# Last output stage: prompts' partial sums ahead of the last scans, gate folds and eight final products on GpSimd, last block's roots interleaved

### Which function is being tuned?

```python
def odd_mixer(h, w_in, w_out, conv_w, conv_b, gate_w, gate_b, lam, s0):
    xb, g = jnp.split(h @ w_in, 2, axis=-1)
    xc = centred_dwconv(xb, conv_w, conv_b)
    for d in range(2):
        gates = einsum(xblk, gate_w[d]) + gate_b[d]      # per block of 128 channels
        r, i = sigmoid(gates[0]), sigmoid(gates[1])
        log_a = -RG_C * r * softplus(-lam[d])
        a = exp(log_a)
        u = sqrt(-expm1(2.0 * log_a)) * (i * xc)
        hs, h_fin = linear_recurrence(a, u, s0[:, d])    # d == 1 runs backwards
    y = (outs[0] + outs[1]) * silu(g)
    return y @ w_out, finals

xc = xc + gt_c * m_c;  xs = xs + gt_s * m_s              # gated residual
y_prompt = rmsnorm(xc, final_gain); y_sample = rmsnorm(xs, final_gain)
```

### Which lines change?

- In block 7 ScalarE takes Square and root of direction 0, then of direction 1, where it took both Squares and then both roots.
- In block 7 TensorE's matmuls of the silu path for the latent tokens, `g(7, 0)` and `g(7, 1)` (16 each), stand after the fourth and the eighth pair of gate matmuls, where they stood behind block 6's sums.
- The four prompt tiles' sums over k = 0 to 6 are issued ahead of block 7's last result; only the k = 7 matmuls wait for it.
- The eight folds of the latents' output weights move from VectorE to GpSimd, in the order 6, 7, 0 to 5, and the weights are loaded in that order.
- For tiles 16, 17, 0, 1, 4, 5, 8 and 9 the final product is split: ScalarE scales by the reciprocal root, GpSimd multiplies by the gain row.
- The turn, copy and store of the final states come later, among the output tiles.

```diff
--- before.py
+++ after.py
@@ -617,6 +617,11 @@
     def out_x(L, l, i):
         return L.xin[out_slot(l, i // 2)][:, i % 2, :]
 
+    OUT_POOL = [i for jp in OUT_PAIRS[1][0:8:2] for i in (2 * jp, 2 * jp + 1)]
+
+    def out_rows(i):
+        return sg["y_rows_pool" if i in OUT_POOL else "y_rows"]
+
     def out_turned(k):
 
         return banks[4 + k // 2].bitcast(BF16)[:, 512 * (k % 2):512 * (k % 2 + 1)]
@@ -936,15 +941,35 @@
 
         def out(p, l, L):
             tiles = OUT_TILES[l]
+
+            def seven(j):
+                i = tiles[j]
+                q.wait_ge(*sg["rg_y"].at(6))
+                for half in range(2):
+                    for k in range(7):
+                        q.wait_ge(*sg["bare"].at(l))
+                        pe.matmul(out_bank(l, i, half), lhsT=yT_all[:, k, 128 * i:128 * (i + 1)], rhs=L.woutg[1][:, k, 512 * half:512 * (half + 1)], start=k == 0, stop=False)
+
             if l == 1:
-                q.wait_ge(*sg["rg_fin"].at(7))
-                q.wait_ge(*sg["rg_taken"].at((7, 0, 2, None)))
-                pe.transpose(out=banks[4][0:32, 0:128], in_=rgfin.rearrange("p s d c -> p (s d c)"), identity=ident_f).then_inc(*sg["rg_turned"].up(0))
+                early = 2 + rg_turn("A", 6, 2) % 2
+                seven(early)
+                for j, n in ((0, 0), (1, 1), (5 - early, 2)):
+                    q.wait_ge(*sg["rg_taken"].at((7, 0, n, None)))
+                    seven(j)
             for j, i in enumerate(tiles):
                 c, deep = out_cond(i), 4 if l == 1 else 2
-                if l == 1 and j == 2:
-                    q.wait_ge(*sg["rg_last"].at(0))
+                if l == 1 and j < 4:
+                    for half in range(2):
+                        q.wait_ge(*sg["rg_y"].at((7, 0, "last")))
+                        pe.matmul(out_bank(l, i, half), lhsT=yT_all[:, 7, 128 * i:128 * (i + 1)], rhs=L.woutg[1][:, 7, 512 * half:512 * (half + 1)], start=False, stop=True).then_inc(*sg["out_mm"].up((p, i, half)))
+                    continue
+                if l == 1 and j == 7:
+                    q.wait_ge(*sg["rg_fin"].at(7))
+                    q.wait_ge(*sg["out_res"].at((p, tiles[3], 1)))
+                    pe.transpose(out=banks[7][0:32, 0:128], in_=rgfin.rearrange("p s d c -> p (s d c)"), identity=ident_f).then_inc(*sg["rg_turned"].up(0))
                 for half in range(2):
+                    if l == 1 and j == 7 and half == 1:
+                        q.wait_ge(*sg["rg_last"].at(0))
                     if j >= deep:
                         q.wait_ge(*sg["out_res"].at((p, tiles[j - deep], half)))
                     elif l == 0:
@@ -1033,12 +1058,14 @@
                         gates(c, d, i)
                         if c + 1 < 8 and 5 * d + i in (1, 3, 5, 7):
                             xb(c + 1, (5 * d + i) // 2)
+                        if c == 7 and 5 * d + i in (3, 7):
+                            g(7, d)
                 if c + 1 < 8:
                     xb(c + 1, 4)
                 if c >= 1:
                     for i in range(3):
                         add(c - 1, i)
-                for i in range(3):
+                for i in range(3) if c < 7 else (2,):
                     g(c, i)
 
         stages = dict(pre=pre, hgrn=hgrn, attn=attn, out=out, rg=rg)
@@ -1281,15 +1308,21 @@
                     X(x)
             D(51)
 
+        def unit(p, i, L):
+            q.wait_ge(*sg["rstd"].at((p, i)))
+            act.activation(out=out_x(L, 1, i), in_=out_x(L, 1, i), func=AF.Copy, scale=L.stats[:, 2 * i + 1:2 * i + 2]).then_inc(*sg["out_unit"].up((p, i)))
+
         def out(p, l, L):
-            if l == 1:
-                q.wait_ge(*sg["rg_turned"].at(0))
-                act.activation(out=L.fin[0:32, :], in_=banks[4][0:32, 0:128], func=AF.Copy).then_inc(*sg["rg_last"].up(0))
             for j, i in enumerate(OUT_TILES[l]):
+                if l == 1 and j == 6:
+                    q.wait_ge(*sg["rg_turned"].at(0))
+                    act.activation(out=L.fin[0:32, :], in_=banks[7][0:32, 0:128], func=AF.Copy).then_inc(*sg["rg_last"].up(0))
                 if l == 0 and j >= 5 and j % 4 == 1:
                     turned(p, 1, OUT_TILES[0][j - 5] // 4)
                 q.wait_ge(*sg["out_res"].at((p, i, 1)))
                 rms(p, i, out_x(L, l, i), L.junk, L.stats[:, 2 * i:2 * i + 1])
+                if l == 1 and j and OUT_TILES[1][j - 1] in OUT_POOL:
+                    unit(p, OUT_TILES[1][j - 1], L)
             if l == 0:
                 turned(p, 1, OUT_TILES[0][-1] // 4)
 
@@ -1355,10 +1388,15 @@
                         if d == 1:
                             q.wait_ge(*sg["rg_fin"].at(c - 1))
                     act.activation(out=rg_s(L, c, d), in_=L.a[(2 * c + d) % 3], func=AF.Square).then_inc(*sg["rg_a2"].up((c, d)))
-                for d in range(2):
-                    s_ = rg_s(L, c, d)
-                    q.wait_ge(*sg["rg_a2"].at((c, d)))
-                    act.activation(out=s_, in_=s_, func=AF.Sqrt, scale=-0.25, bias=0.25).then_inc(*sg["rg_s"].up((c, d)))
+                    if c == 7:
+                        root(c, d)
+                for d in range(2) if c < 7 else ():
+                    root(c, d)
+
+            def root(c, d):
+                s_ = rg_s(L, c, d)
+                q.wait_ge(*sg["rg_a2"].at((c, d)))
+                act.activation(out=s_, in_=s_, func=AF.Sqrt, scale=-0.25, bias=0.25).then_inc(*sg["rg_s"].up((c, d)))
 
             tap(0)
             for c in range(8):
@@ -1776,7 +1814,8 @@
                 q.wait_ge(*sg["rms"].at((p, i)))
                 dve.reciprocal(out=rstd, in_=ssq).then_inc(*sg["rstd"].up((p, i)))
                 q.wait_ge(*sg["rstd"].at((p, i)))
-                stt(xt, xt, rstd, L.fg, ALU.mult, ALU.mult).then_inc(*sg["y_rows"].up((p, i)))
+                if i not in OUT_POOL:
+                    stt(xt, xt, rstd, L.fg, ALU.mult, ALU.mult).then_inc(*out_rows(i).up((p, i)))
 
             def scale(i):
                 if l == 1:
@@ -1788,8 +1827,6 @@
                 gated(p, 0, 7)
             else:
                 q.wait_ge(*sg[f"gate_t{l}"].at(l))
-                for k in range(8):
-                    gated(p, 1, k)
                 q.wait_ge(*sg["fg"].at(p))
             tiles = OUT_TILES[l]
             for j, i in enumerate(tiles):
@@ -2069,7 +2106,20 @@
             q.wait_ge(*sg["rg_y"].at(6))
             load_bare(pool, 1, 4, 8)
 
-        stages = dict(pre=pre, hgrn=hgrn, attn=attn, out=nothing, rg=rg)
+        def out(p, l, L):
+            if l == 1:
+                q.wait_ge(*sg["gate_t1"].at(1))
+                for k in (6, 7, 0, 1, 2, 3, 4, 5):
+                    q.wait_ge(*out_loaded(l, k).at((l, k)))
+                    q.wait_ge(*(sg["rg_gtmm"].at((7, 1, 4, 1)) if k >= 6 else sg["rg_mul"].at((7, 0)) if k == 0 else sg["rg_scan"].at((7, 0))))
+                    pool.tensor_tensor(out=L.woutg[0][:, k, :], in0=L.raw[k], in1=L.gates[0], op=ALU.mult).then_inc(*sg["woutg"].up((p, 0, k)))
+                q.wait_ge(*sg["fg"].at(p))
+                for i in OUT_POOL:
+                    xt = out_x(L, l, i)
+                    q.wait_ge(*sg["out_unit"].at((p, i)))
+                    pool.tensor_tensor(out=xt, in0=xt, in1=L.fg, op=ALU.mult).then_inc(*out_rows(i).up((p, i)))
+
+        stages = dict(pre=pre, hgrn=hgrn, attn=attn, out=out, rg=rg)
         for p, ph in enumerate(plan):
             while p >= 1 and ph[0] != "attn" and nextw[0] < len(wuses) and (nextw[0] < 2 or wuses[nextw[0] - 2][2] < p):
                 load_w(nextw[0])
@@ -2231,16 +2281,17 @@
                 q.wait_ge(*sg["rg_y"].at((7, 1, "last")))
                 for n in (3, 4, 5):
                     load(n)
-                q.wait_ge(*sg["rg_last"].at(0))
-                sp.dma_start(out=o_rg.rearrange("s d (c p) -> (s d c) p", p=128), in_=L.fin[0:32, :]).then_inc(*sg["o_rg"].up(0, 16))
             for n, jp in enumerate(pairs):
                 if l == 1:
-                    q.wait_ge(*sg["y_rows"].at((p, 2 * jp + 1)))
+                    q.wait_ge(*out_rows(2 * jp + 1).at((p, 2 * jp + 1)))
                 else:
                     q.wait_ge(*sg["out_res"].at((p, 2 * jp + 1, 1)))
                 sp.dma_start(out=dst[256 * jp:256 * (jp + 1), :].rearrange("(j p) n -> p j n", p=128), in_=L.xin[n % depth]).then_inc(*sg[XST[n % depth]].up(("st", l, jp), 16))
                 if n + depth < 10:
                     load(n + depth)
+                if l == 1 and n == 3:
+                    q.wait_ge(*sg["rg_last"].at(0))
+                    sp.dma_start(out=o_rg.rearrange("s d (c p) -> (s d c) p", p=128), in_=L.fin[0:32, :]).then_inc(*sg["o_rg"].up(0, 16))
             for n in range(10 - depth, 10):
                 q.wait_ge(*sg[XST[n % depth]].at(("st", l, pairs[n])))
 
```

### What did one profiled run look like?

One profiled execution on the slowest core, in us unless ns is written; L12 is line 12 of the kernel. 1 busy time (PEld: TensorE's weight loads), 2 busy tenths in 40 slices (PEclk: granted clock), 3 DMA queues, 4 the chain that ended last, 5 costly groups with the idle time before them and its releaser, 6 DMA issues.

```text
span 1235.7 us, 20078 instructions; the slowest of 8 cores (1215.8 to 1235.7 us)
## 1 busy us (share of the span) xinstructions
PE 962.6 (78%) x6661; PEld 465.2 (38%) x6661; DVE 861.7 (70%) x1363; ACT 830.2 (67%) x1104; POOL 93.2 (8%) x111
## 2 busy tenths in 40 slices
PE   0349978786786998887888779967788788877697
PEld 0334434343343544444444334522333333322243
DVE  2445758887788544454454577675899999987997
ACT  4578769897687863554656544557888988899043
POOL 0100010101001241120000100010000000000000
PEclk9979988898888998998999979998899999999799
DMA  9970040404005288488220997842210220023968
GB/s 289 249 158 2 14 35 6 44 1 47 2 1 77 39 117 87 62 112 91 57 43 1 203 192 254 269 98 21 22 18 5 22 22 5 1 34 47 334 224 298
DMA packets 113283, 111.28 MB, mean 90 GB/s; under 512 B 69216, under 2 KB 90912, under 8 KB 112672
## 3 DMA queue, kind: packets, MB, share of 16 engines
q0 software_dynamic: 79392, 28.84, 22.0%
q1 hardware_dynamic: 33792, 81.16, 20.8%
HBM read 114.68 MB, written 24.15 MB: 112 GB/s over the span
## 4 chain that ended last, share of the span: by engine, by line
PE 45%; DVE 15%; ACT 15%; issue 11%; DMA 10%; POOL 1%; SPq 1%; DVEq 1%; ACTq 0%; POOLq 0%
PE psum L650 12%; PE psum L961 9%; PE psum L842 9%; DVE phase L1403 7%; DVE phase L1395 5%; DMA phase<-w_mod 4%; DMA persist<-w_in_e 3%; PE psum L1001 3%; DMA phase<-xall 2%; PE psum L1010 2%; ACT phase L1361 2%; PE psum L702 1%; ACT phase L1357 1%; PE psum L922 1%; DVE phase L1406 1%
## 5 line engine op out<-in xcount | busy, mean ns | idle before, releaser
L650 PE MATMUL psum<-persist 128*128 128x512 bf16 x1280 | 316.8, 398 | 80.4 <-ACT phase L1344 25.7
L650 PEld LDWEIGHTS psum<-persist 128*128 128x128 bf16 x1280 | 124.6, 101 | 251.6 <-issue 130.8
L1395 DVE TENSOR_TENSOR phase<-psum,phase 128x512 f32<-128x512 f32 (+4 forms) x200 | 135.3, 696 | 113.7 <-ACT phase L1268 59.2
L842 PE MATMUL psum<-persist 128*128 128x512 bf16 x608 | 149.7, 395 | 16.0 <-DVE phase L1399 5.9
L961 PE MATMUL psum<-phase,persist 128*128 128x512 bf16 x640 | 145.0, 385 | 2.4 <-DVE phase L1395 2.3
L1403 DVE SCALAR_TENSOR_TENSOR phase<-psum,persist,phase 128x256 bf16<-128x256 f32 (+5 forms) x151 | 122.5, 846 | 15.7 <-PE psum L650 7.8
L1057 ACT ACTIVATE phase<-phase 128x1024 bf16<-128x1024 f32 x60 | 63.2, 1054 | 86.9 <-DVE phase L1395 76.8
L1403 DVE SCALAR_TENSOR_TENSOR phase<-phase 128x512 bf16<-128x512 f32 (+3 forms) x84 | 97.2, 1184 | 30.4 <-ACT phase L1336 18.4
L1395 DVE TENSOR_TENSOR phase<-phase 128x256 bf16<-128x256 bf16 (+10 forms) x162 | 95.5, 620 | 20.4 <-ACT phase L1361 16.1
L1250 ACT ACTIVATE phase<-phase 128x768 bf16<-128x768 f32 (+1 forms) x64 | 50.2, 789 | 87.9 <-DVE phase L1395 83.4
L961 PEld LDWEIGHTS psum<-phase,persist 128*128 128x128 bf16 x640 | 62.5, 99 | 76.6 <-issue 8.4
(11 more groups left out here) (153 smaller groups left out, 1432.0 us busy)
## 6 DMA issues: line engine op xcount, KB each, us to landing
phase<-xall SPq DMA_DIRECT2D x20, 1024.0 KB, 13.5
xres<-phase SPq DMA_DIRECT2D x10, 1024.0 KB, 8.8
phase<-xres SPq DMA_DIRECT2D x10, 1024.0 KB, 14.9
y_all<-phase SPq DMA_DIRECT2D x10, 1024.0 KB, 8.6
phase<-w_mod SPq DMA_DIRECT2D x8, 1024.0 KB, 17.2
persist<-w_in_e POOLq DMA_DIRECT2D x32, 256.0 KB, 8.7
phase<-pm SPq DMA_DIRECT2D x4, 1280.0 KB, 7.1
persist<-w_mod POOLq DMA_DIRECT2D x10, 512.0 KB, 11.4
```

Source lines behind the costliest of these rows:

```text
L650: ins = pe.matmul(out, lhsT=w[:, k, c0:c0 + n], rhs=rhs_of(k), start=k == 0, stop=k == 7)
L842: ins = pe.matmul(bk, lhsT=w[:, k, c0:c0 + 128], rhs=hT_all[:, k, t0:t0 + 512], start=k == 0, stop=k == 7)
L1395: return dve.tensor_tensor(out=out, in0=in0, in1=in1, op=op)
```

### How long did it take before?

| What | us |
|---|---|
| Time, median of three runs | 1230.1 |
| The profiled execution's own time | 1237.15 |
| Its span on the slowest core (core 5) | 1235.7 |
| Spans of the eight cores | 1215.8 to 1235.7 |
| Busy on core 5: TensorE | 962.6 |
| VectorE | 861.7 |
| ScalarE | 830.2 |
| GpSimd | 93.2 |
| Mean granted TensorE clock on core 5 | 0.928 |

### What happened to the run time?

Slower: a run takes 1.4% more time than it did.

The changed kernel takes 1247.6 us (median of four runs, 1240.2 to 1251.4) against 1230.2 us before (median of four as well): a ratio of 1.0138, 95% interval 1.0095 to 1.0182. The change makes the kernel slower by about 17 us. The forecast was 1235 us, at most 1246 us. Some executions of any of these kernels take some per cent longer, with half of the cores at a lower clock; the ratios and intervals here leave them out.

What follows compares the result with a forecast made beforehand. TensorE's 55.69 us of latent matmuls bound the end, so only their start counted: roots 4.2 us back, silu matmuls about 2.6 us lost twice, folds taking turns, partly overlapped; plus 5 us, 1235 us, range 1221 to 1246.

Steps and rivals of the forecast that it cites:

- what follows the latents' start stays as it was: Kernel's end: TensorE's 256 latent matmuls run without a pause for 55.69 us; only their start, at 1170.88, moves.
- fill idle time and save nothing by themselves: Prompts' early sums on TensorE: issued ahead of block 7's last result, they use idle time and bring no gain themselves.
- take turns: GpSimd's folds beside VectorE's scans and sums: engines alternate where both read two SBUF tensors; chance 0.65, partly overlapped, plus 5 us.
- the full form of the turns: VectorE's some 15 us after 1146 and GpSimd's 16 us add up; latents start near 1177 to 1179, plus 6 to 8 us.
- partly overlapped: GpSimd's folds and VectorE's scans and sums alternate but overlap in part: plus 5 us, giving the 1235 us point forecast.
- A GpSimd product costs 2.0 us: Folds on GpSimd: each product estimated at twice a 0.98 us memset, 2.0 us, so 16 us for eight.
- The roots' order gives 4.2 us back: Block 7 on ScalarE: the first root skips the second Square (2.34 us) and its wait (1.88 us), 4.2 us.
- the sixteen matmuls placed twice among the gates cost 5.2 us: Block 7's gates: sixteen silu-path matmuls, 3.5 us, stand twice on TensorE; ScalarE runs dry about 2.6 us each time.
- GpSimd's final products stay hidden: Output tiles: GpSimd's final products cost no time, since VectorE has slack against TensorE's 3.48 us a tile.

### Why was the prediction wrong: the step "what follows the latents' start stays as it was"?

The change made the kernel slower by 1.4% (1247.6 us against 1230.2 us, ratio 1.0138, interval 1.0095 to 1.0182). The main cause is not one part but three, each of which delays the latents' matmuls at the end: the gate folds on GpSimd, which hold up VectorE's last scans and sums; the copy of the final states, which TensorE waits for in its eighth output tile; and the silu path's matmuls among block 7's gates, which let ScalarE run dry. With the three undone together the kernel was back at the time before, a ratio of 1.0019 (0.9995 to 1.0043), and the stretch from VectorE's first product of block 7 to the end of the span, here called the tail, fell from 134.1 to 115.0 us (115.8 us before; medians of eight cores). Undone one at a time, each shortened the tail by about 5 us (4.7, 5.0 and 5.8 us).

Step by step:

1. *TensorE's latent matmuls take 55.69 us, and nothing behind their start changes.* This is the step that failed. They took 65.6 us. Some 5 us of that is one stop (4.3 to 6.0 us on the eight cores): the diff puts a transpose of the final states into TensorE's order at the eighth tile, lets its second half wait for ScalarE's copy out of the same PSUM bank, and puts this copy behind two more tiles of ScalarE's work. On core 7 TensorE transposed at 1177.09 us, ScalarE copied at 1184.70 us, TensorE went on at 1185.09 us. With the copy two tiles earlier in ScalarE's order no core had the stop. The other 4.8 us are clock: the 256 matmuls were busy for 60.5 us. On core 7 TensorE had idled 9.5 us ahead of them and 6.0 us in them; the mean granted clock read 0.81 in the first idle stretch and 0.88 to 0.90 in the stretches behind the two, a mixture of the levels of 1.2 and 2.4 GHz, where it had been 1.00. Part of this goes back to the prompts' sums. Before, their 64 matmuls ended 1.53 us ahead of the latents (core 5); issued early, they left a gap there. With the three parts undone and these sums still early, TensorE idled 11.6 us and the first 48 latent matmuls took 12.25 us; with the sums held back as well, it idled 0.74 us and they took 10.52 us. So the early sums account for about 1.7 us of the 4.8 us. The prediction read that the early sums "fill idle time and save nothing by themselves", and missed that idle time was also moved.

2. *The eight folds on GpSimd and VectorE's scans and sums take turns, so the latents start 6 to 8 us later, or 5 to 6 us earlier if they overlap; likeliest plus 5 us.* The mechanism was right. VectorE's stretch from the first multiply to the last sum grew from 23.6 us to 37.7 to 39.6 us, and the way from there to the first latent matmul shrank from 11.1 us to 2.3 to 3.0 us, a net loss of 6 to 7 us, as by the full form of the turns. The turns were nearly complete: eight products at 2.35 us and VectorE's instructions of the same window at their former durations, about 11 us, make about 30 us by my estimate, and side by side they took 27.3 us. With the folds on VectorE again the 23.6 us were back on all eight cores while the transfers stayed, so GpSimd is the cause. With the folds held back until the last sum, VectorE's additions with both operands in SBUF stretched to 3.55 and 4.38 us for two, and those with one operand in PSUM stayed at 1.28 us. The Trainium skill, page "SBUF — State Buffer", section "Who interferes with whom", says that a VectorE instruction with at most one SBUF input outside its two-port modes does not contend with GpSimd, and one with two SBUF inputs contends with a GpSimd instruction that reads SBUF; for the additions the trace agrees. But VectorE's small copies, with one SBUF input, grew too (0.36 to 2.31 us for two), and no run tells why. My point forecast leaned on "partly overlapped", for which no row spoke.

3. *A GpSimd product costs 2.0 us, twice a memset.* Mis-sized: 2.35 us where nothing competes, 3.4 us on average beside the scans (27.27 us for eight), against 1.15 us on VectorE. The Trainium skill, page "GPSIMD Engine Reference", section "3.1 Elementwise — side-by-side cycle accounting", gives 4497 ns for a float32 addition of 2048 elements, 1.96 times VectorE's time; by that, 1024 elements are estimated at about 2.25 us, and the trace agrees. That item 2 still came out at 6 to 7 us is in part luck: with 2.35 us a product the same sum would have given about 3 us more, and the small overlap took that back.

4. *The roots' order gives 4.2 us back, the sixteen matmuls placed twice among the gates cost 5.2 us, net plus 1 us.* The cost was right: ScalarE ran dry for 2.49 and 2.70 us, and with only the silu order undone the first multiply came 5.4 us earlier. The gain was right only for the core that I read. There, and on one other, this stretch took 16.7 us before; on the other six it took 15.1 us, and with only the silu order undone it took 12.6 us. So the roots' order gave 2.5 us on most cores, and the net loss was 2.9 us.

5. *GpSimd's final products stay hidden.* They showed in VectorE's work beside them (one final product of VectorE's took 3.11 us on core 7, where 1.28 us is usual), but with the other three parts undone they stood as in the changed kernel, and TensorE ran the latents without a pause, in 57.2 us.

Items 2 and 4 together make about 9 us, and that sum alone would still have been inside the range. What put the time outside is item 1.

The single repairs can't be ranked by their times. Their ratios were 1.0129 (folds), 1.016 (copy) and 1.0096 (silu order) where the changed kernel has 1.0138, and the intervals reach 5 us to either side, 14 us for the copy: as much as each repair is worth in the tail. Moreover, the granted clock among the latents fell to 0.81 for stretches in which TensorE was busy all the time, on six cores with the folds back on VectorE, and on cores 0 to 3 in the two other repairs and with the folds held back. With the folds back TensorE's busy time for the latents rose from 60.5 to 63.3 us, and to no more than 61.2 us on the two cores without such a stretch. An idle stretch ahead doesn't explain it: with the folds held back, core 1 had no stop in its last 208 matmuls and took 49.44 us for them, core 5 neither and took 45.06 us. The changed kernel's profiled execution and that with the three undone had no such stretch, and what brings it on is open. On the cores without it the tail was 7.0, 8.0 and 6.8 us shorter than the changed kernel's median.

### What carries over to other kernels?

- Before a product moves from VectorE to GpSimd, list what VectorE does in the same window: if it reads two tensors in SBUF, count both engines' work as one queue for a first estimate, and move only what fits beside instructions that read PSUM.
- An instruction put into the middle of the bounding engine's stream is on the critical path through everything that its consumer stands behind. Follow the partner's order up to it, here two tiles of ScalarE's work for a copy of 0.25 us.
- Work that fills an early gap of TensorE leaves a gap where it stood. If that is right ahead of the bounding stretch, its first matmuls run at a lower clock (12.25 us instead of 10.52 us for 48 here), and the gain is gone.
- Two profiled executions can differ by as much as the change does in parts that it doesn't touch (here 14.5 us, in the changed kernel's favour). Compare the stretch that changed, and then the medians of the times.

### What I had not expected of the hardware

VectorE's copies of 128x2 elements, 0.36 us for two, took 2.31 us beside GpSimd's products: even the smallest instruction can be held up. And TensorE's granted clock has a reading of 0.81 that no idle time precedes: with the folds back on VectorE, core 4 had 1.00 from 1191 to 1208 us and 0.81 from 1209 to 1223 us, busy all the time in both. In three profiled executions the cores of one half of the chip had it and the others did not.
